# A first expert step made of the first seven tiles' tokens, run amid the routing of the last tile

**Profile.** How to read it: one execution, slowest core, us unless ns; L and a number is a source line. 1 busy time by engine, 2 the same in 40 slices (tenths; PEclk the granted TensorE clock), 3 DMA queues, 4 the chain that set the end, 5 groups by cost and what they waited for, 6 DMA issues and landing times.

```text
span 905.6 us, 15333 instructions
## 1 busy us (share of the span) xinstructions
PE 879.0 (97%) x5937; PEld 454.3 (50%) x5937; DVE 362.4 (40%) x1021; ACT 326.4 (36%) x908; POOL 111.7 (12%) x89
## 2 busy tenths in 40 slices
PE   9999999999998999999999998989999999999995
PEld 6465454444465556666666565673333333333333
DVE  2822135443375555565655556762111111111130
ACT  1532433333376665565655556111111111111110
POOL 4913200000000000000000000011212222222111
PEclk9999999999999999999999999999999999999997
DMA  9953522221273012010110504989999999999942
GB/s 351 364 212 140 163 93 94 93 94 47 114 297 110 1 71 70 2 70 25 47 50 22 209 2 160 416 333 361 354 387 391 381 393 392 388 392 381 374 119 33
DMA packets 38616, 181.00 MB, mean 200 GB/s; under 512 B 8528, under 2 KB 10480, under 8 KB 23952
## 3 DMA queue, kind: packets, MB, share of 16 engines
q1 hardware_dynamic: 29088, 160.09, 45.1%
q0 software_dynamic: 6912, 17.32, 7.7%
q10 hardware_dynamic: 2544, 2.61, 0.8%
HBM read 155.05 MB, written 32.80 MB: 207 GB/s over the span
## 4 chain that ended last, share of the span: by engine, by line
PE 93%; DVE 3%; DMA 1%; issue 1%; ACT 1%; SPq 0%; DVEq 0%; ACTq 0%
PE ps L1841 21%; PE ps L2319 19%; PE ps L2151 10%; PE ps L2337 9%; PE ps L2087 6%; PE ps L2053 5%; PE ps L2067 5%; PE ps L1895 3%; PE ps L2302 3%; PE ps L2251 2%; PE ps L1943 1%; PE ps L2116 1%; PE ps L1971 1%; DMA arena<-in_w_in 1%; PE ps L2172 1%
## 5 line engine op out<-in xcount | busy, mean ns | idle before, releaser
L1841 PE MATMUL ps<-arena 128*128 128x512 f32 x440 | 193.1, 594 | 1.3 <-DVE arena L1405 1.0
L2319 PE MATMUL ps<-arena 128*32 128x512 f32 x1536 | 172.1, 599 | 0.8 <-ACT arena L1227 0.8
L1841 PEld LDWEIGHTS ps<-arena 128*128 128x128 f32 x440 | 82.1, 189 | 102.2 <-issue 101.3
L2151 PE MATMUL ps<-arena 128*128 128x512 f32 x224 | 114.6, 595 | 0.3 <-DVE arena L1515 0.3
L2319 PEld LDWEIGHTS ps<-arena 128*32 128x32 f32 x1536 | 47.9, 110 | 106.6 <-issue 105.6
L1102 ACT ACTIVATE arena<-arena 128x256 f32<-128x256 f32 (+6 forms) x144 | 82.8, 576 | 21.0 <-DVE arena L1570 20.5
L2337 PE MATMUL ps<-arena 128*32 128x512 f32 x768 | 87.0, 592 | 0.6 <-ACT arena L1250 0.6
L1480 DVE COPY arena<-ps 128x256 f32<-128x256 f32 (+2 forms) x108 | 46.5, 431 | 94.1 <-PE ps L2067 93.3
L1790 DVE SCALAR_TENSOR_TENSOR arena<-ps,arena 128x256 f32<-128x256 f32 x24 | 11.6, 484 | 160.3 <-ACT arena L1244 160.3
L1570 DVE CUSTOM_DVE_ANT_0 arena<-ps,arena 128x256 f32<-128x256 f32 (+6 forms) x144 | 75.0, 540 | 0.0
L796 POOL DMA_INDIRECT arena<-h_rows,arena x24 | 25.0, 1043 | 367.7 <-DVE arena L1739 347.8
(11 more groups left out here) (197 smaller groups left out, 949.3 us busy)
## 6 DMA issues: line engine op xcount, KB each, us to landing
arena<-in_wexp SPq DMA_DIRECT2D x92, 1024.0 KB, 21.7
arena<-in_x SPq DMA_DIRECT2D x18, 512.0 KB, 7.0
arena<-in_w_in SPq DMA_DIRECT2D x7, 1024.0 KB, 9.5
arena<-in_xT SPq DMA_DIRECT2D x9, 512.0 KB, 5.8
x_scaled<-arena SPq DMA_DIRECT2D x4, 1024.0 KB, 9.2
x_sums<-arena SPq DMA_DIRECT2D x4, 1024.0 KB, 8.0
arena<-x_scaled SPq DMA_DIRECT2D x8, 512.0 KB, 4.1
arena<-x_sums SPq DMA_DIRECT2D x4, 1024.0 KB, 4.8
```

The source lines that it names most:

```text
L1841: ins = mm(bank(b), lhs[:, k], weights_of(ps_, name, k), start=(start and k == 0), stop=(k == 3), skip_group_check=not start)
L2151: ins = mm(bank(6), turned[t % 2][:, c], w_out[:, c, 512 * n:512 * n + 512], start=(c == 0), stop=(c == KD - 1))
L2319: ins = mm(bank(s % 2)[u:u + UNIT], xgt[:, s % 2, k, u:u + UNIT], stored(expert_of(s, q), k * 512), start=(k == 0), stop=(k == KD - 1), ti ...
```

**Old kernel.**

| | us |
|---|---|
| median of 3 runs | 906.34 (905.48 to 906.75) |
| the profiled execution | 907.38, its span 905.6 |
| TensorE busy in the span | 879.0 (97%) |
| VectorE busy | 362.4 (40%) |
| ScalarE busy | 326.4 (36%) |
| GpSimd busy | 111.7 (12%) |
| chain that ended last | TensorE 93%, VectorE 3%, DMA 1% |

**Reference program.**

```
def _hier_moe(t, ...):                      # t: tokens x 1024
    g_prob = softmax(t @ w_rg + b_rg)       # 4 groups
    g_top_p, g_top = top_k(g_prob, 1)
    e_sel = (t @ w_re + b_re)[g_top]        # 8 experts of that group
    e_top_v, e_top = top_k(e_sel, 2)
    gate = softmax(e_top_v) * g_top_p       # 0 for all other experts
    for e in 32 experts:
        hdn = silu(t @ w_gate[e]) * (t @ w_up[e]) * gate[:, e]
        out += hdn @ w_down[e]
# the layer: x = x + heads @ w_out;  y = x + _hier_moe(rmsnorm(x))
```

**Modification.** Experts 0 and 1 keep 96 places each, but they lie differently: places 0 to 63 of both make step 0, and places 64 to 95 of both go to step 1 with 64 places of expert 2. The first 64 places of either are filled by tokens of the first seven tiles alone (the counts from which the last two tiles go on are raised to at least 64 for these two experts). The table of step 0 is made by itself by 28 matmuls with two columns (first_blocks, early slots_out), so that its gather comes before the last tile's norm in VectorE's order; gate_up(0) stands in TensorE's order between the last tile's logits and the count of its tokens. The other steps' table has 23 columns of places instead of 24 and is finished as before after the last tile's choice; gather(1) waits for it. Most throw-away matmuls of the stretch are gone. The load of expert 4 waits for the landing of gather 0, the load of expert 6 is split over three waits, and the buffer of expert 0 comes free after step 1 instead of step 0.

```diff
+SPLIT = 2
+AHEAD = 2 * UNIT
...
 def expert_of(s, q):
 
+    if s < 2:
+        return (q // 2, (0, 1, 2, 2)[q])[s]
     return (4 * s + q) // 3
 
 
@@ -168,11 +172,11 @@
 
 
 def first_step(e):
-    return 3 * e // 4
+    return 0 if e < SPLIT else 3 * e // 4
 
 
 def last_step(e):
-    return (3 * e + 2) // 4
+    return 1 if e < SPLIT else (3 * e + 2) // 4
...
             sp_.wait_ge(s_ob, NW)
             sp_.wait_ge(s_kv, 16 * 8)
-            for e in range(1, 5):
+            for e in range(1, 4):
                 load_expert(e)
+            sp_.wait_ge(s_g[0], 16)
+            load_expert(4)
             sp_.wait_ge(s_op, 2 * NT)
             load_expert(5)
+            sp_.wait_ge(s_h2o[0], 16 * 5)
+            sp_.wait_ge(s_t2, 2 * NT)
+            load_expert(6, (0,))
+            sp_.wait_ge(s_tab, 2)
+            load_expert(6, (1,))
             sp_.wait_ge(s_free, 1)
-            sp_.wait_ge(s_h2o[0], 16 * 5)
-            load_expert(6)
+            load_expert(6, (2,))
...
-            pool.wait_ge(s_rv, NT)
-            pool.wait_ge(s_h2o[0], 16 * 5)
+            pool.wait_ge(s_h2o[0], 16 * ((EARLY + 1) // 2))
             pool.wait_ge(s_h2o[1], 16 * 4)
             row_bound = pool.to_reg(ROWS - 1)
+            early_bound = pool.to_reg(EARLY * P - 1)
             pool.wait_ge(s_slot, 1)
 
             def gather(s):
                 pool.indirect_dma_start(
-                    out=xg[:, s % 2], out_offset=None, in_=h2d,
+                    out=xg[:, s % 2], out_offset=None, in_=h2d if s else h2d[0:EARLY * P],
                     in_offset=bass.IndirectOffsetOnAxis(ap=slot_token[:, s:s + 1], axis=0),
-                    bounds_check=row_bound, oob_is_err=False).then_inc(s_g[s % 2], 16)
+                    bounds_check=row_bound if s else early_bound, oob_is_err=False).then_inc(s_g[s % 2], 16)
...
-            for s in range(2):
-                gather(s)
+            gather(0)
+            pool.wait_ge(s_slot, 3)
+            for r in range(2):
+                pool.wait_ge(s_r[r], NT)
+            pool.wait_ge(s_h2o[0], 16 * 5)
+            gather(1)
             pool.wait_ge(s_bx, 1)
             gather(2)
...
-            choice_exps(1)
-            second_exps(1)
...
             rows_t_out(0)
+            nc.scalar.activation(xgt[:, 0, 4:8], bank(3).rearrange("p (g c) -> p g c", g=4), ACT.Copy).then_inc(s_xv, 1)
+            choice_exps(1)
+            second_exps(1)
+            nc.scalar.preload_act_table(ACT.Silu)
+            gate_out(0)
+            hidden_t_out(0)
+            expert_out(0)
             rows_t_out(1)
-            for s in range(NSTEP):
-                act.wait_ge(s_gu, s + 1)
-                if s >= 2:
-                    act.wait_ge(s_h, s - 1)
-                nc.scalar.activation(sil[:, s % 2], bank(s % 2, 0, FF), ACT.Silu).then_inc(s_sil, 1)
-                if s >= 1:
-                    expert_out(s - 1)
+            rows_t_out(2)
+            gate_out(1)
+            rows_t_out(3)
+            hidden_t_out(1)
+            for s in range(2, NSTEP):
+                gate_out(s)
+                expert_out(s - 1)
                 if s + 2 < NSTEP:
                     rows_t_out(s + 2)
-                act.wait_ge(s_ht, s + 1)
-                nc.scalar.activation(hdt[:, s % 2], bank(4, 0, FF).rearrange("p (f c) -> p f c", f=2),
-                                     ACT.Copy).then_inc(s_hta, 1)
+                hidden_t_out(s)
             expert_out(NSTEP - 1)
...
+                ts_(low_, x, SPLIT - 0.5, float(UNIT), ALU.is_lt, ALU.mult)
                 link(nc.vector.reciprocal(w12_[:, :, 0:1], v1_))
-                link(tt_(w12_[:, :, 1:2], w12_[:, :, 0:1], e12_, ALU.mult))
+                tt_(w12_[:, :, 1:2], w12_[:, :, 0:1], e12_, ALU.mult)
+                link(tt_(slots_, low_, x, ALU.mult))
+                stt_(base_, x, float(CAP), slots_, ALU.mult, ALU.subtract)
+                link(stt_(shift_, low_, (SPLIT - 1) * AHEAD / UNIT, slots_, ALU.mult, ALU.subtract))
+                link(tt_(base_, base_, c_far[:, t0:t1].unsqueeze(2).broadcast_to([P, t1 - t0, 2]), ALU.add))
...
+            def first_blocks():
+
+                for a, x in enumerate((c_token, w12)):
+                    at, x = (y.rearrange("p t k -> p (t k)")[:, 0:2 * EARLY].unsqueeze(2) for y in (slotbf, x))
+                    ins = stt_(first_block[:, :, a], at, 0.0, x, ALU.is_equal, ALU.mult)
+                ins.then_inc(s_in, 1)
...
+            link(ts_(ahead, c_iota, SPLIT - 0.5, float(AHEAD), ALU.is_lt, ALU.mult))
             choose_group(0, EARLY)
             choose_first(0, EARLY)
             choose_second(0, EARLY)
-            residual(LAST, 0, 6)
             logits_out(SAMPLE)
             weights(0, EARLY)
+            residual(LAST, 0, 6)
             find_slots(0, EARLY)
+            row_masks(0, 2 * EARLY, in_row)
+            first_blocks()
             residual(LAST, 1, 7)
-            row_masks(0, 2 * EARLY, in_row)
+            block_masks(0, 2 * EARLY, in_block, hot_block, s_in, 1)
+            tt_(counted, ps[:, EARLY * NE:EARLY * NE + NE], ahead, ALU.max)
+
+            def slots_out(c0, c1, made):
+                n = c1 - c0
+                ts_(slot_token[:, c0:c1], made[:, 0:n], float(FAR), None, ALU.add).then_inc(s_slot, 1)
+                nc.vector.tensor_copy(slot_weight[:, c0:c1], made[:, n:2 * n]).then_inc(s_slot, 1)
+
+            dve.wait_ge(s_tab, 1)
+            slots_out(0, 1, bank(1, 0, 2))
...
             norm_row(LAST)
-            dve.wait_ge(s_h2o[SAMPLE % 2], 16 * (SAMPLE // 2 + 1))
-            block_masks(0, 2 * EARLY, in_block, hot_block, s_in)
             dve.wait_ge(s_t2, 2 * NT)
             nc.vector.tensor_copy(turned[LAST % 2][:, 4:8], bank(7).rearrange("p (g c) -> p g c", g=4)).then_inc(s_h2v, 1)
             logits_t_out(LAST)
...
+            block_masks(2 * EARLY, 2 * NT, late_block, late_hot, s_in, 1)
+            link(tt_(cntv, bank(7, 2 * NE, 3 * NE), counted, ALU.add))
+            gated(0)
+            dve.wait_ge(s_tab, 2)
+            slots_out(1, NSTEP, bank(1, 64, 64 + 2 * NB))
...
             count_blocks()
-            rows_t_out(0)
+            expert_out(0)
+            rows_t_out(1)
             overflow_slots()
             dve.sem_inc(s_free, 1)
-            rows_t_out(1)
-            for s in range(NSTEP):
-                dve.wait_ge(s_sil, s + 1)
-                nc.vector.scalar_tensor_tensor(hd[:, s % 2], bank(s % 2, FF, 2 * FF), slot_weight[:, s:s + 1],
-                                               sil[:, s % 2], ALU.mult, ALU.mult).then_inc(s_h, 1)
-                if s >= 1:
-                    expert_out(s - 1)
+            rows_t_out(2)
+            gated(1)
+            rows_t_out(3)
+            for s in range(2, NSTEP):
+                gated(s)
+                expert_out(s - 1)
...
+            last_out(1, 0, 2)
             pe.wait_ge(s_mb, 1)
-            positions(0, EARLY).then_inc(s_cum, 1)
-            last_out(1, 4, KD).then_inc(s_op, 1)
-            keep_busy(17)
+            positions(0, EARLY, bank(0))
+            last_out(1, 2, KD).then_inc(s_op, 1)
+            keep_busy(3)
+            pe.wait_ge(s_in, 1)
+            for n in range(2 * EARLY):
+                ins = mm(bank(1, 0, 2), in_row[:, n], first_block[:, n].rearrange("p a c -> p (a c)"),
+                         start=(n == 0), stop=(n == 2 * EARLY - 1))
+            ins.then_inc(s_tab, 1)
+            keep_busy(4)
+            pe.wait_ge(s_in, 2)
+            pe.wait_ge(s_slot, 2)
+            early_tables(0, 5)
             pe.wait_ge(s_h2, NT)
             for half in range(2):
                 turn_h2(LAST, half, 6 + half)
-            keep_busy(3)
+            early_tables(5, 10)
             router(LAST)
-            keep_busy(2)
-            turn_logits(LAST)
-            pe.wait_ge(s_in, 1)
-            for n in range(2 * EARLY):
-                mm(bank(1, 0, 2 * NSTEP), in_row[:, n], in_block[:, n].rearrange("p a c -> p (a c)"), start=(n == 0), stop=False)
-            keep_busy(9)
-            pe.wait_ge(s_mb, 2)
-            pe.wait_ge(s_rv, NT)
-            positions(EARLY, NT)
-            for s in range(NT):
-                ins = mm(ps[:, NT * NE:NT * NE + NE], ones, mb[:, s], start=(s == 0), stop=(s == NT - 1))
-            ins.then_inc(s_cum, 1)
-            keep_busy(10)
-            pe.wait_ge(s_in, 2)
-            for n in range(4):
-                ins = mm(bank(1, 0, 2 * NSTEP), late_row[:, n], late_block[:, n].rearrange("p a c -> p (a c)"),
-                         start=False, stop=(n == 3))
-            ins.then_inc(s_tab, 1)
-            keep_busy(20)
-            pe.wait_ge(s_slot, 2)
+            early_tables(10, 13)
...
+                if s == 1:
+                    pe.wait_ge(s_slot, 4)
                 if s >= 2:
                     pe.wait_ge(s_h, s - 1)
                 for k in range(KD):
-                    if s == 0 and k == 4:
-                        rows_t(1)
```

(114 more changed lines are left out.)

**Outcome.** New time over old: 1.0084, so slower.

The kernel after took 912.95 us (median, 912.65 to 914.83) against 906.55 us on the same chip: ratio 1.0084, 95% interval 1.0069 to 1.0099. By the medians it is 6.4 us slower (by the ratio 7.6), where 7 us less were forecast.

The account below looks back on a forecast made before the run. TensorE was taken to set the end, hardly idling from the first expert matmul on, with weights limiting the gain. 5 us of longer routing minus 11.8 saved gave about 7 us less: 899.3 us, between 895.5 and 904.5.

Parts of the forecast that it names:

- Step 0's 11.8 us leave the path: Step 0 moves into the filler while the last tile is routed: rows 1.09, gate and up 7.09, down 3.62 us.
- The routing chain grows by about 5 us: Last tile's routing: about 4 us more on VectorE, about 1 for the late count; full table near 606, gate_up(1) near 613.5.
- Gather 1 lets TensorE start 5.65 us after the table's write: Between full table and step 1: gather 1 landed near 611.5, by the 5.65 us seen for gather 0 before.
- The earlier expert 6 partly fills the DMA engines' gap: Weight loads before the steps: expert 4's wait idles DMA some us; earlier expert 6 partly fills the gap before (share 0.69).
- The strongest way to the other side: Held loads lose more DMA time, TensorE waits for weights later, routing chain longer: 909 us; slower given chance 0.08.

**Why the prediction was wrong.**

The main cause: the weights of the experts had next to no slack, and the change makes their stream about 5 us later, so TensorE waits 4.5 us for weights near 840 and runs 1.7 us longer at half clock behind that. With 6 MB of loads cut amid the steps these waits were gone and the changed kernel took 906.53 us against 905.67 before (ratio 1.0009, 0.9999 to 1.0019). The forecast gain was missing besides: the third step's gate_up began at 631.36 instead of 631.61, 0.25 us earlier instead of 7.

- **Step 0's 11.8 us leave the path.** They did: at gate_up(1) step 0 lay behind TensorE.
- **The routing chain grows by about 5 us.** This step failed. I had the full table near 606 and gate_up(1) near 613.5, 5 us after the first gate_up of before; they came at 611.5 and 620.0. The term was 11.4 us instead of 5, which ate the 11.8. I had priced the chain at full clock. The 28 two-column matmuls of the first table kept TensorE busy by the profile, and yet its granted clock went from 1.00 to 0.50 (1.2 instead of 2.4 GHz) behind them, in all four kept traces with this table. With the same matmuls 128 columns wide it stayed at 1.00 behind them, in both kept traces; with that alone changed it stayed so through the routing, and the full table was written at 606.45, as forecast. So at full clock the sum for the table was right, and the half clock is what it lacked: it stretched the way from the norm to the logits by 5.0 us, and VectorE's wait for the count inside gate_up(0) to 3.1 us instead of 1.7. The Trainium skill ("TensorE: Matmul & The Clock Gate", Part 1) says that the throttled clock is the default state and activity releases it; the trace agrees as to the return, at 603 amid gate_up(0), while the fall came with the engine busy by its rows.
- **Gather 1 lets TensorE start 5.65 us after the table's write.** It took 6.6 us, 6.1 of them from issue to landing. When the routing was made faster by the wide table, issue to landing took 10.3 us, beside the loads that had been held for gather 0, and gate_up(1) began at 620.0 as before: this step would have failed even at full clock. Taking away expert 4's wait as well, with the 6 MB cut, moved the price to gather 0: 11.5 us instead of 5.5. The Trainium skill ("DMA: Bandwidth & Descriptors", Issuing engines are not separate DMA queues) says that DMAs started by different engines run on the same 16 DMA engines and interleave; these landings agree.
- **The earlier expert 6 partly fills the DMA engines' gap.** This failed too, and it is what turned no gain into a loss. Expert 6's later pieces wait for the full table and the overflow places, which came late (the weight queue waited 16.1 and 12.1 us for them). I put at nothing that expert 0's buffer is now held until step 1, so that expert 7 starts at 629.9 instead of 618.4. The engines idled 10.7 us from 580 to 640 against 5.5. The hold alone, put into the kernel before, cost 4.4 us (910.19 against 905.82, ratio 1.0054, 1.0037 to 1.0071), with nothing else changed.
- **The strongest way to the other side** named just this, late weights and a longer chain, at 909 us; it was given 8 in 100. The DMA share of 1.02 in the steps was read as a limit on the gain, and it was in truth a reason against it: here the share was 1.02 from 640 on, and what the stream lost ahead of that came out as TensorE's wait near 840.

Left open: how the rest of the loss (6.4 less the hold's 4.4 us) divides between expert 4's gate and expert 6's waits. Without the gate alone the time was 914.93 us (ratio 1.0098, 1.0080 to 1.0116, which overlaps the changed kernel's 1.0069 to 1.0099), but the profiled execution had a longer half clock, which covers what the gate itself is worth. Why the clock falls behind the narrow matmuls is open too. A kernel with the count ahead of gate_up(0) was not run.

**What to carry to other kernels.**

When a stream of loads is full for most of a stage, ask of every change first what it does to the stream's start: a buffer held one step longer cost 4.4 of 906 us here, and the wait that it caused stood 250 us further on. Work moved into a filler is worth nothing if the next step waits for the chain that the filler covered; follow that chain with the moved work in each engine's order, at the clock the engine will have. And holding back bulk loads for one small gather can drop them onto the next one: with the routing made faster, gather 1 took 10.3 us instead of 6.1.

**What was not expected of the hardware.**

- 28 matmuls of 128x128 weights and 2 columns took 3.19 us, 28 of 128 columns 3.29 us: the columns were almost free. Only the narrow ones were followed by a fall of the granted clock from 1.00 to 0.50, which lasted some 17 us although TensorE was busy in all but 1.2 us of it.
- The half clock behind the narrow matmuls did not last equally long from one execution to another. In four executions the first 40 matmuls of gate_up(0), amid which the clock came back, took 5.85, 6.03, 7.33 and 7.40 us.
- Gather 0 landed in 5.5 us with the weight loads held for it (6.6 in the run with the wide table), and in 10.4 and 11.5 us in the two runs in which expert 4's load of 3.1 MB ran beside it.
